# Picks of two tables gathered alternately, six of the last sixteen mixed on VectorE, and the second modulation inside the first layer's retrieval

**Trace summary.** The page is one execution under the profiler, slowest core; times in us unless marked ns, Lnnn a source line. Parts: engine busy times, 40 slices in busy tenths (PEclk is TensorE's granted clock), DMA queues, the critical chain, the costliest instruction groups (busy, mean ns, idle before and its releaser), DMA issues.

```text
span 2848.9 us, 21674 instructions
## 1 busy us (share of the span) xinstructions
PE 2229.8 (78%) x7751; PEld 1110.1 (39%) x7751; DVE 1173.6 (41%) x2823; ACT 500.7 (18%) x1080; POOL 1029.1 (36%) x1028
## 2 busy tenths in 40 slices
PE   6998947677667786947678667779886889999997
PEld 2463923233223333913233223334455444344333
DVE  1241566776766302475776665310253330011001
ACT  2131111112111112111112111120133010000001
POOL 0000457777777710457777777700000000000000
PEclk9967978888888898968888889889956889999999
DMA  8424589999999968589999999934400069999996
GB/s 323 158 80 174 190 313 398 408 409 409 407 408 409 408 234 291 219 309 387 406 405 408 407 408 409 409 146 158 156 37 0 0 247 393 395 394 393 393 394 237
DMA packets 292267, 864.07 MB, mean 303 GB/s; under 512 B 19368, under 2 KB 26664, under 8 KB 291904
## 3 DMA queue, kind: packets, MB, share of 16 engines
q0 software_dynamic: 147456, 536.94, 47.9%
q1 hardware_dynamic: 144704, 325.73, 30.7%
HBM read 861.54 MB, written 1.05 MB: 303 GB/s over the span
## 4 chain that ended last, share of the span: by engine, by line
PE 60%; DMA 19%; DVE 8%; POOL 4%; ACT 4%; issue 2%; SPq 2%; DVEq 0%; ACTq 0%
PE bank L1705 30%; PE bank L1505 17%; DMA arena<-in_w_up 11%; DMA ring<-in_down,arena 7%; PE bank L1951 5%; POOL ring L564 3%; DVE ring L1075 2%; SPq L537 2%; PE bank L1559 2%; DMA ring<-in_mod_w 2%; POOL arena L564 1%; PE bank L1544 1%; PE bank L1545 1%; DVE arena L1075 1%; PE bank L1610 1%
## 5 line engine op out<-in xcount | busy, mean ns | idle before, releaser
L1705 PE MATMUL bank<-arena 128*128 128x512 f32 x1024 | 513.7, 666 | 399.4 <-ACT arena L711 399.4
L1705 PEld LDWEIGHTS bank<-arena 128*128 128x128 f32 x1024 | 217.8, 216 | 693.8 <-issue 349.8
L1075 DVE SCALAR_TENSOR_TENSOR arena<-arena,h 128x1024 f32<-128x1024 f32 x256 | 312.5, 1225 | 397.3 <-DMA arena<-in_down,arena 388.5
L564 POOL DMA_INDIRECT arena<-in_down,arena x256 | 263.9, 1031 | 554.5 <-DVE arena L1059 477.1
L1705 PE MATMUL bank<-ring,arena 128*128 128x512 f32 x1024 | 444.7, 592 | 0.0
L1075 DVE SCALAR_TENSOR_TENSOR ring<-ring,h 128x1024 f32<-128x1024 f32 x256 | 312.5, 1225 | 15.9 <-DMA ring<-in_down,arena 5.7
L564 POOL DMA_INDIRECT arena<-in_up,arena x256 | 263.5, 1029 | 116.9 <-issue 76.2
L711 ACT ACTIVATE arena<-const,arena 128x128 f32<-128x128 f32 x512 | 195.3, 398 | 580.7 <-PE bank L1705 580.7
L1705 PEld LDWEIGHTS bank<-ring,arena 128*128 128x128 f32 x1024 | 194.7, 190 | 244.8 <-issue 244.8
L564 POOL DMA_INDIRECT ring<-in_down,arena x256 | 258.5, 1010 | 79.7 <-issue 63.4
L564 POOL DMA_INDIRECT ring<-in_up,arena x256 | 242.9, 949 | 79.5 <-issue 76.3
(11 more groups left out here) (380 smaller groups left out, 1954.9 us busy)
## 6 DMA issues: line engine op xcount, KB each, us to landing
ring<-in_w_gate SPq DMA_DIRECT2D x32, 2048.0 KB, 18.0
ring<-in_mod_w SPq DMA_DIRECT2D x24, 2048.0 KB, 15.8
ring<-in_w_up SPq DMA_DIRECT2D x16, 2048.0 KB, 19.2
arena<-in_w_up SPq DMA_DIRECT2D x16, 2048.0 KB, 20.0
ring<-in_w_down SPq DMA_DIRECT2D x16, 2048.0 KB, 14.2
arena<-in_w_down SPq DMA_DIRECT2D x16, 2048.0 KB, 18.9
ring<-in_w_in SPq DMA_DIRECT2D x9, 2048.0 KB, 7.9
ring<-in_peer_w_q SPq DMA_DIRECT2D x8, 2048.0 KB, 8.2
```

The costliest lines, as they stand in the source:

```text
L564: pool.indirect_dma_start(out=gslot(l, k), out_offset=None, in_=table, in_offset=bass.IndirectOffsetOnAxis(ap=idx_all[:, t, 16 * hh + k:16 ...
L1075: v.scalar_tensor_tensor(out=row, in0=row, scalar=1.0, in1=h[:, t], op0=ALU.mult, op1=ALU.mult, accum_out=act[:, t, 16 * hh + k:16 * hh + ...
L1705: ins = pe.matmul(bank[2 * t + c][:, :], diag[:, k % 4], row[:, 512 * c:512 * c + 512], start=hh == 0 and k == 0, stop=hh == 7 and k == GS ...
```

**Timings so far.**

| what | before |
|---|---|
| median of three runs | 2857.85 us |
| the profiled execution's own time | 2850.84 us |
| its span in the trace | 2848.9 us |
| PE, DVE, ACT, POOL busy | 78%, 41%, 18%, 36% of the span |
| granted TensorE clock, mean | 0.863 |
| bytes moved | 864.07 MB, mean 303 GB/s |
| of them the gathers' queue (q0) | 536.94 MB |
| retrieval of layer 0: gathers from about 330 us, experts added by | 1036 us |
| modulation of layer 1 | 1036 to 1105 us |
| retrieval of layer 1: gathers from about 1165 us, last matmul ends | 1886 us |

**Task.**

```python
for l in range(2):
    m = silu(c) @ mod_w[l] + mod_b[l]             # 6 rows of 1024: shift, scale and gate of two halves
    h = rms_norm(x, norm1_g[l]) * (1 + sc1) + sh1
    x = x + g1 * mixer(h)                         # l = 0: attention and a gated MLP; l = 1: pooling
    h2 = rms_norm(x, norm2_g[l]) * (1 + sc2) + sh2
    # retrieval: 8 heads, 16 picks each out of 16384 experts, by product keys
    idx, gate = top16(h2 @ w_q, sub_keys)         # for each token and head
    a = gelu(einsum('thkd,td->thk', down[idx], h2))
    x = x + g2 * einsum('thk,thkd->td', gate * a, up[idx])
```

**Modification.**

1. The order of the gathers: after the 16 picks of down 0, picks alternate one by one (down g pick k, up g-1 pick k). Slots are handed out by the place of a pick in this order.
2. Of the last block's 16 up picks, six (8, 10, 11, 13, 14, 15) are not turned into diagonals and matmuls; VectorE multiplies them by their weights, sums them, scales the sum by the gate row and adds it to x.
3. Modulation of layer 1: chunks 0 to 9 are loaded into the two ring slots that aren't lent, and computed one after each up block from block 4 to 13 of layer 0's retrieval; chunks 10 and 11 after up blocks 4 and 5 of layer 1's. Four other PSUM banks hold them, and the biases come in rows of 512 into a part of `hT`. The pool weights and the first chunk of the second layer's `w_q` are also queued during layer 0's retrieval.
4. ScalarE takes the GELU of block g after the diagonals of block g-1, not before them.

```diff
+SHADOW = 4
+HIDDEN = [range(10), range(10, 12)]
+def hidden(l, g):
+    c = HIDDEN[l].start + g - SHADOW
+    return [c] if c in HIDDEN[l] else []
-def gather_blocks():
-    order = [("down", 0)]
+def gather_order():
+    order = [("down", 0, k) for k in range(GSLOTS)]
     for g in range(1, BLOCKS):
-        order += [("down", g), ("up", g - 1)]
-    return order + [("up", BLOCKS - 1)]
+        for k in range(GSLOTS):
+            order += [("down", g, k), ("up", g - 1, k)]
+    return order + [("up", BLOCKS - 1, k) for k in range(GSLOTS)]
+LAST_MIXED = (8, 10, 11, 13, 14, 15)
+LAST_UP = tuple(k for k in range(GSLOTS) if k not in LAST_MIXED)
...
+        def gslot(l, kind, g, k):
+            n = PLACE[kind, g, k] % GSLOTS
+            if n < 8:
+                return G_arena[:, n]
+            return ring[:, lent[l][(n - 8) // 4], 1024 * (n % 4):1024 * (n % 4) + 1024]
...
             load_weights("wq0", 4)
-            load_weights("mod1", 2)
+            sp.wait_ge(S["pq"], 8)
+            load_mod1_bias(0)
+            load_weights("mod1", 6)
+            sp.wait_ge(S["mod"], mod_part(1, 4, 0))
+            load_mod1_bias(1)
+            for c in range(6, 10):
+                load_weight(mod_load(1, c))
             sp.wait_ge(S["idx_ready"], 8)
             load_gain(2)
-            sp.wait_ge(S["x_peer"], NT)
-            load_mod_bias(1)
-            for i in range(wat["mod1"] + 2, wat["mod1"] + 12):
-                load_weight(i)
             load_gain(3)
+            sp.wait_ge(S["mod"], mod_part(1, 8, 0))
+            load_mod1_bias(2)
             load_weights("pool", 1)
+            load_weight(wat["wq1"])
...
             for l in range(2):
-                for b, (kind, g) in enumerate(ORDER):
+                for i, (kind, g, k) in enumerate(ORDER):
...
+                    if i >= GSLOTS:
+                        before, of, j = ORDER[i - GSLOTS]
+                        if before == "down":
+                            pool.wait_ge(S["down_used"], GSLOTS * (BLOCKS * l + of) + j + 1)
+                        else:
+                            pool.wait_ge(S["up_used"], up_no(l, of, j))
...
                 for g in range(BLOCKS + 1):
-                        gelu(g)
                     if g:
                         diagonals(g - 1)
+                    if g < BLOCKS:
+                        gelu(g)
+                    for c in hidden(l, g - 1):
+                        mod_part_out(1, c, 0)
+                    for c in hidden(l, g - 2):
+                        mod_total_out(1, c, 0)
             peer(0)
-            modulation(1, MOD_PARTS[1])
...
+                def mix_last():
+                    t, g = NT - 1, BLOCKS - 1
+                    v.wait_ge(S["peer_w"], BLOCKS * (l + 1))
+                    for i, k in enumerate(LAST_MIXED):
+                        w = act[:, t, 16 * (g % 8) + k:16 * (g % 8) + k + 1]
+                        wait_gathered(v, l, "up", g, k)
+                        if i:
+                            link(v.scalar_tensor_tensor(out=mixed_up, in0=gslot(l, "up", g, k), scalar=w, in1=mixed_up,
+                                                        op0=ALU.mult, op1=ALU.add))
+                        else:
+                            link(v.tensor_scalar(mixed_up, gslot(l, "up", g, k), w, None, ALU.mult))
+                    link(v.tensor_tensor(mixed_up, mixed_up, mod[:, 5], ALU.mult))
+                    link(v.tensor_tensor(x[:, t], x[:, t], mixed_up, ALU.add))
...
                 for g in range(BLOCKS):
-                    for k in range(GSLOTS):
+                    for k in up_picks(g):
...
+                    for c in hidden(l, g):
+                        mod_parts(1, c, 0)
+                    for c in hidden(l, g - 1):
+                        pe.wait_ge(S["in_modb"], 64 * (2 + c // 4 + l))
+                        mod_total(1, c, 0)
             peer(0)
-            pe.wait_ge(S["x_peer"], NT)
-            modulation(1, MOD_PARTS[1])
```

More of the change, by code:

```diff
@@ L86, with up_picks, up_no @@
 MOD_PARTS = [[(c, ctx) for c in range(12) for ctx in range(2 if l == 0 and c < 4 else 1)] for l in range(2)]
-def gather_blocks():
-    order = [("down", 0)]
-    for g in range(1, BLOCKS):
-        order += [("down", g), ("up", g - 1)]
-    return order + [("up", BLOCKS - 1)]
-ORDER = gather_blocks()
-def block_no(l, kind, g):
-    return len(ORDER) * l + ORDER.index((kind, g))
+SHADOW = 4
[5 more added lines that the diff above has]
+    order = [("down", 0, k) for k in range(GSLOTS)]
+    for g in range(1, BLOCKS):
+        for k in range(GSLOTS):
+            order += [("down", g, k), ("up", g - 1, k)]
+    return order + [("up", BLOCKS - 1, k) for k in range(GSLOTS)]
+ORDER = gather_order()
+PLACE = {pick: i for i, pick in enumerate(ORDER)}
+LAST_MIXED = (8, 10, 11, 13, 14, 15)
+LAST_UP = tuple(k for k in range(GSLOTS) if k not in LAST_MIXED)
+UPS = GSLOTS * (BLOCKS - 1) + len(LAST_UP)
+def up_picks(g):
+    return range(GSLOTS) if g < BLOCKS - 1 else LAST_UP
+def up_no(l, g, k):
+    return UPS * l + GSLOTS * g + up_picks(g).index(k) + 1
 def operand(tag, n):
@@ L261, in program @@
         modb = arena[:, ARENA - 1536:ARENA].rearrange("p (g n) -> p g n", g=3)
+        modb1 = hflat[:, 1536:2048]
         assert m1.at <= ARENA - 1536
@@ L302, in kn, with enter, regain @@
             return w.rearrange("(k p) n -> p k n", p=P)[:, :, c0:c0 + n]
-        loads, freed, wat = [], [], {}
+        loads, slots, freed, wat = [], [], [], {}
+        turn = list(range(RING))
+        def enter(load, used):
+            turn.append(turn.pop(0))
+            slots.append(turn[-1])
+            loads.append(load)
+            freed.append(used)
         def stream(tag, aps, used):
             wat[tag] = len(loads)
-            loads.extend(aps)
-            freed.extend(used(c) for c in range(len(aps)))
+            for c, ap in enumerate(aps):
+                enter(ap, used(c))
         lent = {}
         def lend(l):
-            lent[l] = [len(loads) % RING, (len(loads) + 1) % RING]
-            loads.extend([None, None])
-            freed.extend([("up_used", BLOCKS * GSLOTS * (l + 1))] * 2)
+            lent[l] = turn[0:2]
+            for _ in range(2):
+                enter(None, ("x_peer", NT * (l + 1)))
+            for k in lent[l]:
+                turn.remove(k)
+        def regain(l, at):
+            turn[at:at] = lent[l]
         stream("mod0", [kn(a["mod_w"][0], 512 * c, 512) for c in range(4)], lambda c: ("modp", mod_part(0, c, 1) + 1))
@@ L327, in program @@
         lend(0)
-        stream("mod1", [kn(a["mod_w"][1], 512 * c, 512) for c in range(12)], lambda c: ("modp", mod_part(1, c, 0) + 1))
+        stream("mod1", [kn(a["mod_w"][1], 512 * c, 512) for c in range(10)], lambda c: ("modp", mod_part(1, c, 0) + 1))
+        regain(0, 2)
         stream("pool", [a["pool_w"].rearrange("g (k p) e -> p (g k) e", p=P)], lambda c: ("py_pool", 4))
@@ L331, in program @@
         lend(1)
+        stream("mod1_rest", [kn(a["mod_w"][1], 512 * c, 512) for c in range(10, 12)],
+               lambda c: ("modp", mod_part(1, 10 + c, 0) + 1))
         ZC = [(512 * c, min(512, Z_W - 512 * c)) for c in range(10)]
-        stream("in2", [kn(a["w_in_2"], c0, n) for c0, n in ZC], lambda c: ("pin2", 2 * c + 2))
+        stream("in2", [kn(a["w_in_2"], c0, n) for c0, n in ZC[0:2]], lambda c: ("pin2", 2 * c + 2))
+        regain(1, 0)
+        stream("in2_rest", [kn(a["w_in_2"], c0, n) for c0, n in ZC[2:]], lambda c: ("pin2", 2 * c + 6))
         stream("w1k", [a["cmp_w1_k_2"].rearrange("(k p) n -> p k n", p=P)], lambda c: ("hid", 1))
@@ L340, in mod_load, with wait_gathered @@
         def mod_load(l, c):
-            return wat["mod1"] + c if l else wat["mod0"] + c if c < 4 else wat["mod0_rest"] + c - 4
+            first = ("mod0", 0) if c < 4 else ("mod0_rest", 4)
+            if l:
+                first = ("mod1", 0) if c < 10 else ("mod1_rest", 10)
+            return wat[first[0]] + c - first[1]
         def slot(i):
             _, k, n = loads[i].shape
-            return ring[:, i % RING, 0:k * n].rearrange("p (k n) -> p k n", k=k)
+            return ring[:, slots[i], 0:k * n].rearrange("p (k n) -> p k n", k=k)
         w_landed = [S[f"w_landed{i}"] for i in range(RING)]
         def wait_weight(eng, i):
[L352 to L359, removed]
+            eng.wait_ge(w_landed[slots[i]], 16 * sum(loads[j] is not None and slots[j] == slots[i] for j in range(i + 1)))
+        def gslot(l, kind, g, k):
[3 more added lines that the diff above has]
+            return ring[:, lent[l][(n - 8) // 4], 1024 * (n % 4):1024 * (n % 4) + 1024]
+        def wait_gathered(eng, l, kind, g, k):
+            i = PLACE[kind, g, k]
+            eng.wait_ge(S[f"gathered{i % GSLOTS}"], 16 * ((len(ORDER) * l + i) // GSLOTS + 1))
         g_landed = [S[f"g_landed{i}"] for i in range(2)]
@@ L371, in program @@
         moe_landed = w_landed + [S[f"moe_landed{i}"] for i in range(RING, 6)]
```

(125 more changed lines are left out.)

45 lines of the change are left out of this document (15 added, 30 removed).

**After the run.** The edit cost 0.6% of the run time.

The changed kernel took 2873.31 us (median of 11 runs) against 2854.51 us for the kernel before beside it: ratio 1.006, 95% interval 1.0043 to 1.0077. It became slower by 19 us. The forecast was 2830 us, faster by 28 us than the 2857.85 us that it started from.

What follows compares the result with a forecast made beforehand. The retrieval was taken to be bound by its gathers, with the DMA full at 408 GB/s. Tails -40, modulation -69 + 59, stalls +25 took 2858 us, rounded down for smaller gains, to 2830 us, range 2792 to 2868.

Steps and rivals of the forecast that it cites:

- The reading of the bound: Middle of the retrieval: DMA engines full at 408 GB/s, a pick costs 1.28 us, and alternating picks cannot shorten that stretch.
- The modulation's term: Between the layers 69 us vanish; late chunks and other weights return among the gathers, 49 us in layer 0, 10 in layer 1.
- The tails: From each layer's last gather to the experts' sum in x: alternation and six picks on VectorE save 20 us per layer.
- the price of a stall: VectorE's selection, 18 us without a down row used, stalls gathers some 3 us for each of 14 selections: 25 us back.
- The rival named in the forecast: Interrupted TensorE work keeps its clock at half, an up takes 3.5 us, layers slow some 40 us each, about 2890; slower: 0.15.

**Why the prediction was wrong.**

**The main cause.** The change made the gathers alternate between down rows, which only VectorE uses, and up rows, which TensorE uses. So half of the rows that arrive while VectorE selects the next picks (16.1 us without a break, once in two blocks) are rows that only VectorE can release. GpSimd then had no free slot, for up to 8.3 us at a time, and its next issues took up to 1.99 us instead of 0.94. The DMA, which bounds the retrieval, fell from 409 GB/s to 172 behind one such stop and came back over some 20 us. With whole blocks again and the GELU at its old place, all else of the change kept, the kernel took 2826 us, 43 us less than with alternation, and the gathers of the second layer took 699.0 us instead of 749.5. With the later selections left out and alternation kept they took 678.5 us, at the full rate. So neither alternation alone nor the selection alone costs the rate; the two together do. With the selection cut into six pieces between the down rows, they still took 720.2 us: some 37 of the 50 us remained, as will be seen below.

**The reading of the bound** was right: the retrieval is bound by the DMA, a pick costs 1.28 us, and alternation can't shorten the middle. With whole blocks the DMA kept its 408 GB/s.

**The modulation's term** (69 us between the layers vanish, 59 return as weight loads among the gathers) was right. Between the layers 67.7 us vanished. The cleanest price of the return is that of the kernel with whole blocks and the early GELU: its gathers took 742.4 instead of 688.9 us in the first layer, 53.5 where 49 were forecast, and 699.0 instead of 691.7 in the second, 7.3 where 10 were.

**The tails** (from a layer's last gather to the sum in x, forecast 20 us shorter in each layer) were somewhat too large: 13.4 and 16.3 us in the traces. In the first layer ten picks kept TensorE busy from 1084 to 1103 us, behind block 15's last down, whose ups' weights must be made first; and VectorE adds the six picks' sum and then TensorE's. With whole blocks the tail still got 7 and 10 us shorter by the six picks alone, so alternation itself brought about 6 us a layer.

**The step that failed** is the price of a stall. The forecast took the time that 16 slots of 1.28 us cover, 20.5 us, less 4 us of latency, against 18 us without a down row used; it called the rest some 3 us for each of 14 selections, and 25 us in all after what the weights fill. Only six selections of a layer are exposed anew by alternation; the first one stalls the gathers in either order. Beside the kernel with whole blocks and all else kept, those six cost (749.5 - 699.0) / 6 = 8.4 us each in the second layer and (763.3 - 742.4) / 6 = 3.5 us in the first, where more weight loads ran beside the gathers. Together that is 71 us by the traces, not 25. The changed kernel's profiled execution was slower than its median, so this is somewhat high: by the medians it is 43 us net, and 55 us with the 12 us that alternation gained in the tails. The kernel with alternation and all ups on TensorE, profiled at its median, gives 64 us in the same way (758.6 and 746.6 us).

In the second layer the stop itself came out about as forecast. GpSimd stood once for each of the six selections, 20.3 us beyond the usual gaps of 0.3 us, so 3.4 us each. (In the first layer the six stops were longer, 32.5 us or 5.4 us each, but there the kernel with whole blocks has 22.2 us of gaps too, beside the weight loads.) What was put at nothing is what comes behind the stop:

- The issues there were slow, 1.68 to 1.99 us. From pick 64 of the second layer on, the excess of long issues (over 1.1 us) above 0.95 us came to 52.8 us (16.5 before), and the gaps to 20.3 (0.9 before): 36.2 + 19.4 = 55.6 us, where the retrieval grew by 57.8, of which 7.3 are the weights'. Beside the kernel with whole blocks, which has the same weight loads, it is 32.1 us of long issues and 16.3 of gaps, 48.4 of the 50.5 us. So the slow issues cost some 5 to 6 us a selection, more than the stops.
- The queue once lost isn't rebuilt. GpSimd issues a gather every 1.24 us at best and the DMA takes 1.28 us for it, so GpSimd catches up by 0.04 us a pick.

That the 3 us came near the measured stop is partly luck. The forecast's own figures leave 18 - (20.5 - 4) = 1.5 us and not 3. The only 18 us in its rows is ScalarE's longest wait for VectorE, 18.2 us; VectorE's break between down rows measured 16.6 us. And 4 us is the latency of a gather with nothing else in flight (3.1 to 3.4 us from the end of its issue to its landing in the kernel before, 4.2 to 5.1 from its start); with the queue full the median there was 6.9 us in the first layer and 5.7 in the second. With 16.6 us, 5.7 us and the issue's own 0.94 us the same sum gives an estimate of 2.7 us.

**The rival named in the forecast**, TensorE's clock at half because its work is broken up, did not happen: the granted clock rose from 0.863 to 0.914 over the span, 0.96 inside the retrieval, and an up row took 1.98 us. Its price was off as well: 256 ups of 3.5 us in a layer, where one arrives every 2.56, would be 240 us a layer, not 40.

**What stays open.** Why issues take up to 1.99 us instead of 0.94 was not isolated, and they are the larger part of the loss. Cutting the selection into six pieces between the downs took the kernel from 2873 to 2833.5 us, but most of that was the first selection's stall, 16 us a layer, which the kernel before has too. GpSimd had no long gap left in the second layer of that run, and still its gathers needed 720.2 us: beside the kernel with whole blocks, and without that first stall, some 37 us too many, and 33 us more in long issues. In the changed kernel 126 of 896 issues (from pick 64 of each layer on) were over 1.3 us, 41 in the kernel before. In 118 of the 126 VectorE was in a down row's multiplication for more than half of the issue's first 0.94 us. But so it was in 258 issues that were not long, and in the kernel before only 27 of 399 such issues were. The Trainium skill, "SBUF — State Buffer", section "Who interferes with whom", says that a VectorE instruction with two SBUF inputs contends with a GpSimd instruction that reads SBUF; a down is such an instruction and a gather's issue reads its indices. The traces agree so far that nearly all long issues lay under a down, but most issues under a down were not long, and no run here tests it alone.

**What to carry to other kernels.**

Before consumers of one ring of buffers are interleaved, list each consumer's longest unbroken job and compare it with the time that the ring covers; whoever is released in turn stops everybody. Price a stop of the issuer in a transfer-bound stage at its length (3.4 us a selection in the second layer here) plus what the issues behind it lose (5 to 6 us). Where issue and transfer take nearly the same time (1.24 and 1.28 us here), the issuer has nothing to spare, and a queue that was lost isn't rebuilt. When one part of a change is undone, undo what was moved for its sake too: going back to whole blocks without the GELU's old place cost 92 us and looked like evidence against the theory.

**What the runs showed of the hardware.**

- With work spread evenly (1.98 us of matmuls in every 2.56 us) TensorE's mean granted clock was 0.93 to 1.00 of the full 2.4 GHz in windows of 100 us and more inside the retrieval; with some 28 us of matmuls and 12 us of idle in turn (the kernel before, and whole blocks with the early GELU) it was 0.80 to 0.88, a mix of full and half (1.2 GHz) clock.
- GpSimd's issue of one 128-row gather is no constant: 0.93 to 1.99 us in one retrieval.
- A 0.524 MB gather with nothing else in flight landed 3.1 to 3.4 us after the end of its issue (four cases in the kernel before; 3.3 to 3.5 in the changed one). With the queue full the median was 6.9 us in the first layer and 5.7 in the second, from pick 64 on. The Trainium skill, "DMA: Bandwidth & Descriptors", section "Anatomy of one DMA — SWDGE (gpsimd) path", fits 2.0 us plus bytes over 436e3 for one DMA, an estimate of 3.2 us here; the traces agree with it for the gather alone, counted from the end of its issue, and in the full queue the measured times decide.
